# Linear-attention preparation reordered: gate logits ahead of the keys, level exponents and products as seven wide operations each, and evacuations on ScalarE

**Trace summary.** One profiled execution on the slowest core, in us unless ns is written; L12 is line 12 of the kernel. 1 busy time (PEld: TensorE's weight loads), 2 busy tenths in 40 slices (PEclk: granted clock), 3 DMA queues, 4 the chain that ended last, 5 costly groups with the idle time before them and its releaser, 6 DMA issues.

```text
span 412.9 us, 6247 instructions; the slowest of 8 cores (408.3 to 412.9 us)
## 1 busy us (share of the span) xinstructions
PE 379.7 (92%) x2408; PEld 326.0 (79%) x2408; DVE 273.1 (66%) x451; ACT 197.2 (48%) x326; POOL 165.1 (40%) x104
## 2 busy tenths in 40 slices
PE   5899999999959994498999999999999999999994
PEld 3568868758618993498998989879989988899992
DVE  5693697999978699683233331143457988888585
ACT  4673639577484520413011312051536766665554
POOL 2798081306970699078300494849342000000000
PEclk8869999999968999598999999999999999999998
DMA  7982432306530445100046999990699999999601
GB/s 145 364 288 106 150 108 88 117 0 195 200 115 0 162 156 194 52 2 0 2 147 224 314 313 342 344 348 9 215 289 321 331 305 327 333 337 335 216 0 51
DMA packets 22124, 77.86 MB, mean 189 GB/s; under 512 B 2608, under 2 KB 3024, under 8 KB 21968
## 3 DMA queue, kind: packets, MB, share of 16 engines
q1 hardware_dynamic: 21232, 74.59, 53.9%
q10 hardware_dynamic: 864, 2.88, 1.9%
HBM read 76.94 MB, written 0.52 MB: 188 GB/s over the span
## 4 chain that ended last, share of the span: by engine, by line
PE 65%; DVE 26%; DMA 2%; POOL 2%; issue 2%; ACT 2%; SPq 1%; DVEq 0%
PE ps L573 17%; PE ps L1007 7%; PE ps L1044 5%; PE ps L913 5%; PE ps L583 5%; PE ps L637 4%; PE ps L768 4%; PE ps L882 4%; DVE lru_xc L1378 3%; DMA raw_own<-wstream 2%; PE ps L563 2%; DVE lru_ix L1400 2%; PE ps L942 2%; PE ps L840 1%; DVE w_lo L1305 1%
## 5 line engine op out<-in xcount | busy, mean ns | idle before, releaser
L486 POOL TENSOR_SCALAR w_hi<-raw_own 128x1024 fp32r<-128x1024 f32 x23 | 34.2, 1489 | 73.4 <-DMA raw_own<-wstream 42.3
L491 POOL TENSOR_TENSOR w_lo<-raw_own,w_hi 128x1024 fp32r<-128x1024 f32 x22 | 60.1, 2731 | 1.8
L486 POOL TENSOR_SCALAR w_hi<-raw_gla 128x1024 fp32r<-128x1024 f32 x11 | 11.5, 1049 | 52.6 <-DMA raw_gla<-wstream 39.8
L491 POOL TENSOR_TENSOR w_lo<-raw_gla,w_hi 128x1024 fp32r<-128x1024 f32 x11 | 26.0, 2365 | 0.9
L573 PEld LDWEIGHTS ps<-ht,raw_h 128*128 128x128 f32 x208 | 24.6, 190 | 0.6
L573 PE MATMUL ps<-ht,raw_h 128*128 128x130 f32 x208 | 24.9, 274 | 0.0
L1130 ACT ACTIVATE lru_ra<-ps,par 64x512 f32<-64x512 f32 x16 | 11.0, 685 | 24.9 <-PE ps L612 24.7
L1378 DVE SCALAR_TENSOR_TENSOR lru_xc<-lru_xr,par,lru_xc 128x1023 f32<-128x1023 f32 (+2 forms) x12 | 21.4, 1786 | 0.4
L583 PE MATMUL ps<-a_hi,w_hi 128*128 128x512 f32 x64 | 21.5, 418 | 0.0
L573 PEld LDWEIGHTS ps<-h_own,raw_own 128*128 128x128 f32 x160 | 18.6, 190 | 2.2 <-issue 2.0
L583 PE MATMUL ps<-a_lo,w_hi 128*128 128x512 f32 x64 | 20.3, 399 | 0.0
(11 more groups left out here) (277 smaller groups left out, 1082.8 us busy)
## 6 DMA issues: line engine op xcount, KB each, us to landing
raw_own<-wstream SPq DMA_DIRECT2D x54, 512.0 KB, 7.1
raw_gla<-wstream SPq DMA_DIRECT2D x39, 512.0 KB, 8.9
raw_h<-wstream SPq DMA_DIRECT2D x28, 512.0 KB, 7.1
x<-xT SPq DMA_DIRECT2D x7, 512.0 KB, 11.8
raw_own<-xtok SPq DMA_DIRECT2D x7, 512.0 KB, 3.2
raw_h<-wstream ACTq DMA_DIRECT2D x4, 512.0 KB, 6.1
mem_raw<-memT SPq DMA_DIRECT2D x1, 1024.0 KB, 4.9
raw_own<-wstream SPq DMA_DIRECT2D x2, 384.0 KB, 10.3
```

Of the source, the lines that this page charges most:

```text
L486: pool.tensor_scalar(w_hi[:, i % SPLIT, :], raw(n)[:, :], 1.0, 1.0, ALU.mult, ALU.mult).then_inc(s_hi["pool"], 1)
L491: pool.tensor_tensor(w_lo[:, SPLIT_AT[n] % SPLIT, :], raw(n)[:, :], w_hi[:, SPLIT_AT[n] % SPLIT, :].bitcast(F32), ALU.subtract).then_inc(s ...
```

**Old kernel.**

| what | us |
|---|---|
| median of the runs | 414.74 |
| profiled execution, span | 412.9 |
| PE busy / DVE busy / ACT busy in the span | 379.7 / 273.1 / 197.2 |
| PE, `k` 1 projection (L583) ends, first `xk` starts | 137.2 |
| DVE, level exponents (L1494, L1495), 28 operations | 157.5 to 168.3 |
| DVE, last `kd_lo` ends | 175.5 |
| DVE, level products (L1520, L1521), 28 operations | 177.5 to 187.3 |
| DVE, recurrence of tile 3 (L1388 to L1403) | 125.0 to 131.5 |
| PE, first `L768` group behind the level products starts | 187.4 |
| PE busy from 210 to 290 us | 80.0 of 80 |

**Reference program.**

```python
def _gla_chunk_step(state, inp):
    q, k, v, g = inp
    c = q.shape[2]
    b = jnp.cumsum(g, axis=2)
    inter = jnp.einsum('bhcd,bhde->bhce', q * jnp.exp(b), state)
    diff = b[:, :, :, None, :] - b[:, :, None, :, :]
    causal = jnp.tril(jnp.ones((c, c), dtype=bool))[:, :, None]
    decay = jnp.exp(jnp.where(causal, diff, -jnp.inf))
    scores = jnp.einsum('bhid,bhjd,bhijd->bhij', q, k, decay)
    intra = jnp.einsum('bhij,bhje->bhie', scores, v)
    b_last = b[:, :, -1, :]
    k_dec = k * jnp.exp(b_last[:, :, None, :] - b)
    state = jnp.exp(b_last)[..., None] * state + jnp.einsum('bhjd,bhje->bhde', k_dec, v)
    return state, inter + intra
...
def reference(...):
        h = _rmsnorm(x, g_mix[l])
        u = h @ w_in[l]
        q, k, v, og, gk_lr, xr, xg = jnp.split(u, offsets, axis=-1)
        glog = jax.nn.log_sigmoid((gk_lr @ w_gk[l]) + b_gk[l]) / GLA_GATE_NORMALIZER
...
        o = _gla(qh, kh, vh, gh)
        o = o * lax.rsqrt(jnp.mean(o * o, axis=-1, keepdims=True) + EPS) * g_gla_head[l]
        y_gla = o.reshape(bsz, s, D_GLA) * jax.nn.silu(og)
        xc = _causal_dwconv(xr, conv_lru_w[l], conv_lru_b[l])
        hr = _rglru(xc, w_rg_a[l], b_rg_a[l], w_rg_x[l], b_rg_x[l], lru_lambda[l])
        y_lru = hr * jax.nn.gelu(xg, approximate=True)
        x = x + jnp.concatenate([y_gla, y_lru], axis=-1) @ w_mix_out[l]
...                                   # cross-attention, gated MLP, final RMSNorm
```

**Modification.** The gate logits are computed ahead of both `k` projections, and ScalarE evacuates them with the bias added, into places of their own; a PSUM pair is now freed by whoever evacuated what it held. `gk_lr` is evacuated ahead of the last LRU convolution. The recurrence of LRU tile 3 moves on DVE behind the decayed keys and the level exponents, and ScalarE copies the own tokens of each scan. Each level's exponents are one subtraction over 256 elements whose sign is removed by one Abs of the whole `lev` on ScalarE; each level's products are one multiplication by a tile `kq` that holds own keys and queries side by side, filled by ScalarE. The sums of the memory's squares go to other PSUM banks.

```diff
-          ("xr", 3), ("gk", 0), ("og", 2), ("og", 3), ("q", 0), ("q", 1), ("k", 0), ("k", 1)]
+          ("xr", 3), ("gk", 0), ("k", 0), ("og", 2), ("og", 3), ("q", 0), ("q", 1), ("k", 1)]
...
-BIG = [("xr", 0), ("xr", 1), ("xr", 2), ("xr", 3), ("gk", 0), ("k", 0), ("z", 0), ("z", 1), ("k", 1)]
+BIG = [("xr", 0), ("xr", 1), ("xr", 2), ("xr", 3), ("gk", 0), ("z", 0), ("z", 1), ("k", 0), ("k", 1)]
 BIG_AT = {key: n for n, key in enumerate(BIG)}
+
+EVACUATED = {key: n + 1 for n, key in enumerate(
+    [("xr", 0), ("xr", 1), ("xr", 2), ("gk", 0), ("xr", 3), ("k", 0), ("k", 1)])}
...
-        kk = at("kk", [P, 2, S], F32, R1)
-        kd = at("kd", [P, 2, PRE, CH], F32, R1 + 8 * KIB)
-        bsum = at("bsum", [P, 2, CH], F32, R1 + 15 * KIB)
+        kk = at("kk", [P, 2, S], F32, R2)
+        kd = at("kd", [P, 2, PRE, CH], F32, R1)
...
-        lev = at("lev", [P, NL, 2, CH], F32, R2)
+        gk_a = at("gk_a", [P, 2, S], F32, R1)
+        gk_b = at("gk_b", [P, 2, S], F32, R1 + 8 * KIB)
+        kq = at("kq", [P, 2, 2, CH], F32, R1 + 18 * KIB)
...
+        lev = at("lev", [P, NL, 2, CH], F32, A_LO + OWN_T)
...
+            def main_free(u):
+
+                before = BIG[u - 2]
+                if before[0] == "z":
+                    pe.wait_ge(s_zevac, before[1] + 1)
+                else:
+                    pe.wait_ge(s_evac, EVACUATED[before])
+
             def big(key, inside):
                 u, n = BIG_AT[key], SLOT[key]
                 ready(n)
                 if u >= 2:
-                    pe.wait_ge(s_evac, u - 1)
+                    main_free(u)
...
-                pe.wait_ge(s_evac, max(u - 1, BIG_AT["gk", 0] + 1))
+                pe.wait_ge(s_evac, EVACUATED["gk", 0])
+                main_free(u)
...
-            big(("k", 0), {3: (lambda: gates(3, 0),)})
-            gate_logits(0)
-            gates(3, 1)
-            gate_logits(1)
+            for j in range(2):
+                gate_logits(j)
...
-                pe.wait_ge(s_sig, 8 * LRU_TILES)
-                pe.matmul(ps[:, 4, 0:N_MEM], ones[:, :], m_acc[:, :], start=True, stop=True)
+                pe.wait_ge(s_sevac, len(SMALL))
+                pe.matmul(ps[:, 6, N_MEM:2 * N_MEM], ones[:, :], m_acc[:, :], start=True, stop=True)
...
+            big(("k", 0), {3: (lambda: gates(3, 0),), 7: (lambda: gates(3, 1),)})
             big(("k", 1), {2: (mem_squares,)})
...
                 pe.wait_ge(s_sevac, len(SMALL))
+                pe.wait_ge(s_mstd, 2)
...
             pe.wait_ge(s_kd, 2)
-            pe.wait_ge(s_mstd, 2)
+            pe.wait_ge(s_sig, 8 * LRU_TILES)
...
+            def lru_own(t):
+
+                act.wait_ge(s_scan, t + 1)
+                act.activation(h_lru[:, t, :], lru[t % 2]["ix"][:, FIRST:], ACT.Identity).then_inc(s_y, 1)
+
+            for t in range(3):
+                if t == 2:
+                    lru_own(0)
+                    act.wait_ge(s_y, 1)
+                for half in range(2):
+                    lru_sigmoids(t, half)
+                lru_exps(t)
+                lru_roots(t)
+
+
+            act.wait_ge(s_mh, KT)
+            for j in range(2):
+                u = BIG_AT["z", j]
+                act.wait_ge(s_big, u + 1)
+                act.activation(gk_b[:, j, :], flat(main[u % 2]), ACT.Identity, bias=col("b_gk", j)).then_inc(s_zevac, 1)
+            lru_own(1)
+            act.wait_ge(s_y, 2)
+            lru_sigmoids(3, 0)
+            act.wait_ge(s_msum, 1)
+            act.wait_ge(s_zevac, 2)
             step(act.activation(gk_a[:, :, :], gk_b[:, :, :], ACT.Abs))
+            lru_sigmoids(3, 1)
+            lru_exps(3)
             step.settle()
             step(act.activation(gk_a[:, :, :], gk_a[:, :, :], ACT.Exp, scale=-1.0))
             step.settle()
             act.activation(gk_a[:, :, :], gk_a[:, :, :], ACT.Ln, bias=1.0).then_inc(s_lse, 1)
+            lru_roots(3)
+            act.wait_ge(s_mssq, 1)
+            act.activation(m_rstd[:, :], ps[:, 6, N_MEM:2 * N_MEM], ACT.Sqrt, scale=1.0 / D, bias=eps[:, 0:1])\
+                .then_inc(s_mstd, 1)
+            act.activation(m_rec[:, :], ps[:, 7, N_MEM:N_MEM + 2], ACT.Sqrt, scale=1.0 / D, bias=eps[:, 0:1])\
+                .then_inc(s_mstd, 1)
             load_table(ACT.Exp)
...
+            act.wait_ge(s_sevac, len(SMALL))
+            act.activation(kq[:, 1, :, :], qq[:, :, HALO:], ACT.Identity).then_inc(s_kq, 1)
+            act.wait_ge(s_evac, EVACUATED["k", 1])
+            act.activation(kq[:, 0, :, :], kk[:, :, S - CH:], ACT.Identity).then_inc(s_kq, 1)
+
+            act.wait_ge(s_ex_in, 4)
+            act.activation(lev[:, :, :, :], lev[:, :, :, :], ACT.Abs).then_inc(s_labs, 1)
+            act.wait_ge(s_labs, 1)
+            act.activation(lev[:, :, :, :], lev[:, :, :, :], ACT.Exp, scale=-scale).then_inc(s_ex, 1)
+
+            for h in range(GLA_HEADS):
                 act.wait_ge(s_v, h // 2 * 2 + 2)
                 act.activation(vT[:, h, :], value_place(h), ACT.Identity).then_inc(s_ve, 1)
 
-            for h in range(2):
-                own_value(h)
-            act.wait_ge(s_ex_in, 4)
-            act.activation(lev[:, :, :, :], lev[:, :, :, :], ACT.Exp, scale=scale).then_inc(s_ex, 1)
-            for h in range(2, GLA_HEADS):
-                own_value(h)
-
+            for t in (2, 3):
+                lru_own(t)
+            act.wait_ge(s_y, LRU_TILES)
             for c in range(PRE):
...
+                if t >= 2:
+                    dve.wait_ge(s_scan, t - 1)
...
-                step(dve.tensor_tensor_scan(b["ix"][:, :], b["ra"][:, :], b["ts"][:, :], 0.0, ALU.mult, ALU.add))
-                step.settle()
-
-                dve.tensor_copy(h_lru[:, t, :], b["ix"][:, FIRST:]).then_inc(s_y, 1)
+                dve.tensor_tensor_scan(b["ix"][:, :], b["ra"][:, :], b["ts"][:, :], 0.0, ALU.mult,
+                                       ALU.add).then_inc(s_scan, 1)
 
...
             recurrence(1)
-            branch(3)
             u = BIG_AT["gk", 0]
             dve.wait_ge(s_big, u + 1)
 
             dve.wait_ge(s_hown, KT)
             dve.tensor_tensor(gk_lr[:, :], flat(main[u % 2])[0:GK_ROWS, :], rstd[0:GK_ROWS, :],
                               ALU.mult).then_inc(s_evac, 1)
+            branch(3)
             for i in range(2, 4):
                 evacuate_own(("og", i), og[:, i, :])
             for j in range(2):
                 evacuate_own(("q", j), qq[:, j, :], DK ** -0.5)
             recurrence(2)
+            dve.wait_ge(s_scan, 3)
             evacuate(kk[:, 0, :], ("k", 0))
 
-            def gate_logits(j):
-                u = BIG_AT["z", j]
-                dve.wait_ge(s_big, u + 1)
-                dve.tensor_scalar(gk_b[:, j, :], flat(main[u % 2]), col("b_gk", j), None, ALU.add).then_inc(s_evac, 1)
-
-            for j in range(2):
-                gate_logits(j)
-            recurrence(3)
-            dve.wait_ge(s_mstd, 2)
-            dve.reciprocal(m_rstd[:, :], m_rstd[:, :]).then_inc(s_mrec, 1)
-            dve.reciprocal(m_rec[:, :], m_rec[:, :]).then_inc(s_mrec, 1)
-            evacuate(kk[:, 1, :], ("k", 1))
-
-
-
-            dve.wait_ge(s_mh, KT)
             flat_kd = kd[:, :, :, :].rearrange("p j c i -> p j (c i)")
 
             LAST = PRE * CH - HALO
-            step(dve.memset(flat_kd[:, :, LAST:], 0.0))
             dve.wait_ge(s_lse, 1)
             step(dve.scalar_tensor_tensor(gk_b[:, :, :], gk_b[:, :, :], 0.0, gk_a[:, :, :], ALU.min, ALU.subtract))
             step.settle()
+            step(dve.memset(flat_kd[:, :, LAST:], 0.0))
 
             step(dve.tensor_copy(dec[:, :], gk_b[:, :, PRE * CH - 1]))
             for j in range(2):
@@ -1469,8 +1503,7 @@
                 if j == 0:
                     step(ins)
             ins.then_inc(s_ex_in, 1)
-            dve.wait_ge(s_sevac, len(SMALL))
-            dve.wait_ge(s_mrec, 2)
+            evacuate(kk[:, 1, :], ("k", 1))
 
             def key(i):
 
@@ -1478,25 +1511,34 @@
                 dve.tensor_tensor(xk[:, i, :], ps[:, (i + 2) % 4, 0:N_MEM], m_rstd[:, :], ALU.mult).then_inc(s_xke, 1)
 
 
+            dve.wait_ge(s_evac, EVACUATED["k", 1])
             for j in range(2):
                 dve.wait_ge(s_ex, j + 1)
                 dve.tensor_tensor(flat_kd[:, j, 0:LAST + 1], flat_kd[:, j, 0:LAST + 1], kk[:, j, 0:LAST + 1],
                                   ALU.mult).then_inc(s_kd, 1)
 
+            dve.wait_ge(s_ex_in, 3)
+            own_b = bsum[:, :, :].rearrange("p j i -> p (j i)")
+            for L, m in enumerate(LEVELS):
+
+                sv, bv = (t.rearrange("p (n i) -> p n i", i=2 * m)
+                          for t in (lev[:, L, :, :].rearrange("p j i -> p (j i)"), own_b))
+                ins = dve.tensor_tensor(sv, bv, bv[:, :, m - 1:m].to_broadcast([P, CH // m, 2 * m]), ALU.subtract)
+                if L < NL - 1:
+                    step(ins)
+            ins.then_inc(s_ex_in, 1)
+
+            dve.wait_ge(s_mstd, 2)
```

(100 more changed lines are left out.)

**After the run.** Change in run time: -1.3%.

The changed kernel takes 0.9866 of the time of the kernel before (95% interval 0.9819 to 0.9913): 415.41 us become about 409.8 us, a gain of 5.6 us where 11.1 were forecast. Of the changed kernel's six executions three had a pair of cores at a granted clock near 0.90 and took about 425 us, so the median of all six, 417.52 us, can't be read beside the kernel before; the ratio rests on 407.33 and 410.03 us, without the profiled one (407.0 us), whose cores 4 to 7 were 4.6 us longer than the others in the median.

The account below looks back on a forecast made before the run. From about 120 to 187 us a DVE chain bounds the kernel, with PE idle in its gaps. Old waits -17.3, logits' evacuation +4.7 and other new waiting +1.5 make -11.1 us, giving 403.6 us, range 398.5 to 409.5.

Parts of the forecast that it names:

- VectorE's chain from 120 to 187 us: From about 120 to 187 us a DVE chain bounds the kernel; PE idles in its gaps and is busy throughout behind.
- PE's old waits: Ahead of the turning of `kd` (10.7 us) and second gate logits (5.2): they go, within 17.3 us in all.
- the two level passes: Level exponents and products on DVE: 28 operations each become 7; 10.8 and 9.8 us become about 3 each, 5 if stretched.
- PE's wait of 1.4 us behind the products: PE's wait ahead of the first product behind the level products: it goes, as part of 17.3 us.
- the logits' evacuation: Ahead of the first key projection: ACT is busy until 104.2 us, then evacuates for about 1.1; 4.7 us of idle PE.
- all other new waiting: Tile 3's recurrence ahead of the high parts of `kd`, while PE has keys and values to do: 1.5 us allowed.
- The recurrence of tile 3: 6.5 us of DVE, now ahead of the high parts of `kd`, as their place is free only then.

**Why the prediction was wrong.**

**What was right.** The forecast was faster, and it was. It held that VectorE's chain from 120 to 187 us leaves TensorE (PE) idle, that PE is busy behind it, and that what PE gains there reaches the end. PE's old waits of 10.7 us ahead of the turning (transposition) of the decayed keys and 5.2 us ahead of the second gate logits are gone, the first VectorE operation behind the log-sigmoid starts at 128.6 us instead of 138.5, and the mean core became 9.9 us shorter. The order of the work did that: with the new order and both level passes in their 28 narrow operations the kernel took 0.9748 of the time before, 10.5 us less; with the old order and both passes as 7 wide operations it took 1.0055, 2.3 us more.

**The step that failed.** The prediction reckoned the two level passes, 10.8 and 9.8 us, by the number of their operations, let each shrink to about 3 us, 5 with one or two stretched ones, and counted PE's wait of 1.4 us behind the products among those that go. It had seen single operations stretched from 0.21 to 2.38 us, but did not ask what stretched them. The exponents did shrink, to 2.4 us on six cores and 5.5 on two. The products did on three of eight cores (2.5 us); on the other five they were stretched, to 11.15 us on the slowest, and there PE waited 3.0 us behind them. PE's stretch of decayed-key products takes 32.6 us on those cores and 27.4 on the three; before it was 30.3 on all. From the last of the first sums to the first value product the three cores gained 12.8 us and the five 7.2, and the time is that of the slowest core.

**The main cause.** The gain is about half of the forecast because VectorE's level operations and GpSimd's weight splits exclude each other, and on most cores GpSimd had begun first when the products came. With GpSimd held back until the products were done, they took 2.5 us on all eight cores. With both passes in 28 narrow operations neither was held on any core (3.9 us each), and the gain was 10.5 us of the 11.1 forecast. The width of the products has nothing to do with it: with wide exponents ahead of them, narrow products begun 5.3 to 5.6 us from the turning of the decayed keys were stretched too (9 us and more, on four of the six cores compared), and with narrow exponents ahead of them wide ones begun 6.6 us or later were not (none of six). Where both engines want to work it is who comes first that counts, and here a few tenths of a microsecond decide. Over the eight cores of all eight kernels profiled, the products were long on each of the 29 where they began with 0.19 us or more left of a GpSimd instruction of 1.04 to 1.06 us, and short on each of the other 35, where at most 0.10 us was left.

**Why the merge costs.** Merged exponents end 1.4 us sooner, which brings the products forward into the time where GpSimd may already be at work. With narrow exponents VectorE's deferred recurrence holds an earlier GpSimd instruction up for longer (2.63 us for one of 1.04, where it was 1.23 on the slowest core of the changed kernel), so that GpSimd's next one ends as the products begin. That the merge of the exponents, and not that of the products, makes the difference is read from the lengths of the passes; what each costs in time is not measured. The kernel with both passes narrow is 1.2% faster than the changed one: 0.9748 (0.9709 to 0.9787) against 0.9866 (0.9819 to 0.9913). The mean of its cores is nearly the same (188.7 against 189.6 us from the first sums to the first value product); its longest is not (190.1 against 192.4). A collision that is won on some cores and lost on others widens the spread, and the time is that of a core that lost.

**A second term too small.** The prediction allowed 4.7 us for the logits' evacuation and 1.5 us for all other new waiting. The first was 2.6 us. But PE also waited 6.6 us for the second key tile, which VectorE now evacuates behind its scans. On the slowest core that wait is not on the chain that ended last, which is VectorE's from 128.6 to 177.4 us. With the tile evacuated ahead of the scans the wait went, and one of 8.3 us for the first cross-attention key took its place, while GpSimd's splits, released sooner, stretched the exponents to 7.6 us. The recurrence of tile 3, counted as 6.5 us, took 9.2 on that core in its new place, one 1024-wide product of it 3.37 us instead of 1.22.

**Why seven held products take longer than 28.** In the kernel before six narrow products got through beside GpSimd's first four instructions (6.9 us). Then GpSimd waited 0.76 us for TensorE, and the other 22 ran in that pause and on as one train of 3 us, with GpSimd's next instruction held behind them:

```profile
185.09 3.21 POOL L486 TENSOR_SCALAR w_hi<-raw_own 128x1024 fp32r<-128x1024 f32 x1 [0.76 <-PE ps L768]
```

In the changed kernel four wide ones got through beside GpSimd's first four, a pause of 0.51 us let one more run, and two more instructions of GpSimd held the last two: 11.15 us instead of 9.8.

**What stays open.** GpSimd held back did not make the kernel faster than the changed one (0.9864, 0.9833 to 0.9896): the exponents collided with other splits on two cores, which ended at 403.0 and 407.3 us, and the other six at 395.1 to 400.8. No kernel without any collision was tried, so what the new order is worth with wide passes free on every core is not measured.

**What to carry to other kernels.**

Before an operation of VectorE is costed by its size, look at what GpSimd does in the same microseconds: a row that varies from 0.2 to 2.4 us for one shape is an operation that is held, and fewer operations do not shorten that. Moving work on one engine changes who comes first elsewhere, so read the trace of every core, not of the slowest alone; if the cores fall into two groups, a race may decide the time. To gain from it, order the two engines with a wait or move the work to one that isn't held (the wait alone brought none here, the move was not tried), and check that no other collision is left.

**What the runs showed of the hardware.**

The two engines don't lose alike. A GpSimd split of 2.4 us that found VectorE at its products took 4.55 to 4.71 us behind 7 wide ones and 5.99 to 6.10 us behind 28 narrow ones: it waited for the whole train, in which each product starts 0.08 us before the one ahead of it ends. VectorE behind GpSimd gets one or two operations in between two GpSimd instructions, whatever their width: on the slowest core of the changed kernel, 7 products beside 6 GpSimd instructions took 11.15 us. The Trainium skill, in "SBUF — State Buffer", section "SBUF: two separate sides", says that a VectorE operation with two SBUF inputs and a GpSimd instruction that reads SBUF lock a shared pair of ports against each other, for the whole instruction of whichever starts first. The traces agree as to who is hit: the level operations, both inputs in SBUF, are held, while seven operations that read one input from PSUM (the low part of the decayed keys) took 2.82 us in all, beside a split of 2.5 us. They differ as to how long: the split waited not for one operation but for all 28, and the measurement decides.
